# Values with ones between the heads, sums of squares as two 64-column tiles, and another order of output tiles at the end of layer 1

## The edit

There are three parts. The values of layer 1 are stored as 192 columns per tile, head 0, ones, head 1, so that one matmul of 128 columns gives a head's sums in one half of a bank and its denominators in the other; the two heads use banks 4 and 5, the separate matmuls for the denominators are gone, the Ln of ln1 and the product of divide1 are done in two halves, and GpSimd writes the ones once a sequence (ones1). For the room, x's third block is spilled and reloaded too. A sum of squares is made as two tiles of 64 columns, for 256 tokens each, which go to the two halves of a bank's partitions; Ln takes 256 columns, Exp writes its two halves apart, and two copies of VectorE bring each half across. The output tiles of block 2 are no longer split in two parts of four products: they are made at the end of layer 1 with eight products each, 24 output tiles instead of 32 are filler of the last attention pair (19 instead of 27 of them spread over it), and the sums of squares of blocks 0 and 2 come behind six output tiles instead of four.

```diff
@@ -437,7 +437,7 @@
     def spill(self, si, tb):
-        if tb < 2:
+        if tb < 3:
             yield ("spill", (si, tb))
     def downs(self, l, si, part, tb0, tb1):
@@ -469,7 +469,8 @@
         yield from self.release(9)
     def outproj(self, si, part, tb):
-        n = self.take(("ob", 4 * part), 0)
+        n = self.take(("ob", 0))
         for oc in range(8):
             yield ("o1", (si, part, tb, oc), self.bank(), n)
             yield None
@@ -484,7 +485,7 @@
             if slot == 0 and some == (0, 1):
                 yield from self.rest(filler)
-                filler, pieces, done, at = (self.projections(si, j + 1), 36, 0, 0) if j < 7 else (final, 27, 0, 0)
+                filler, pieces, done, at = (self.projections(si, j + 1), 36, 0, 0) if j < 7 else (final, 19, 0, 0)
             for k, gi in enumerate(some):
                 yield ("s1", (si, j, slot, gi), (scored + k) % 2)
             if before is not None:
@@ -492,6 +493,8 @@
                 if before[:3] == (6, 3, (4,)):
                     for tb in (0, 1):
                         yield ("reload", (si, tb))
+                if before[:3] == (7, 3, (0, 1)):
+                    yield ("reload", (si, 2))
             first = self.pt
             for k, gi in enumerate(some):
                 yield ("e1", (si, j, slot, gi), scored % 2, self.pt)
@@ -521,12 +524,14 @@
     def final1(self, si):
-        for tb in (3, 2, 0, 1):
+        for tb in (3, 0, 1):
             yield from self.outproj(si, 0, tb)
-        yield from self.release(4)
     def layer1(self, si):
         self.use_banks(range(8))
+        for g in range(3):
+            for odd in range(2):
+                yield ("ones1", (si, odd, g))
         for g in (2, 1, 0):
             yield from self.tables1(si, 0, g)
         yield from self.rest(self.around(self.projections(si, 0), self.norm(1, si, 3, "act", 3)))
@@ -535,8 +540,8 @@
         self.use_banks(range(8))
         yield from self.rest(self.outproj(si, 1, 0))
         for tb in range(1, 4):
-            yield from self.rest(self.around(self.outproj(si, 1, tb), self.norm(3, si, tb - 1, "act", 4)))
-        yield from self.release(4)
+            yield from self.rest(self.around(self.outproj(si, 2 if tb == 2 else 1, tb), self.norm(3, si, tb - 1, "act", 4 if tb == 2 else 6)))
+        yield from self.release(8)
     def steps(self):
         for tb in range(2):
@@ -597,16 +602,19 @@
         self.Bh = SCR[:, 0:16384].rearrange("p (j r u) -> p j r u", j=8, r=16)
-        XV = self.xT[:, 0:2].rearrange("p b c t -> p (b c t)").bitcast(BF16)
-        odd = [SCR[:, 16384 + 2048 * i:18432 + 2048 * i] for i in range(9)]
-        even = [XV[:, 2048 * i:2048 * i + 2048] for i in range(8)] + [SCR[:, 34816:36864]]
-        self.Q1 = [[s[g].rearrange("p (r u) -> p r u", r=16) for g in range(3)] for s in (even, odd)]
-        self.K1 = [[s[3 + g] for g in range(3)] for s in (even, odd)]
-        self.V1 = [[s[6 + g].rearrange("p (n d) -> p n d", n=16) for g in range(3)] for s in (even, odd)]
+        XV = self.xT[:, 0:3].rearrange("p b c t -> p (b c t)").bitcast(BF16)
+        even = [XV[:, 7168 * g:7168 * g + 7168] for g in range(3)]
+        odd = [SCR[:, 16384 + 7168 * g:23552 + 7168 * g] for g in range(2)]
+        self.Q1 = [[s[:, 0:2048] for s in even], [s[:, 0:2048] for s in odd] + [SCR[:, 30720:32768]]]
+        self.Q1 = [[q.rearrange("p (r u) -> p r u", r=16) for q in s] for s in self.Q1]
+        self.K1 = [[s[:, 2048:4096] for s in even], [s[:, 2048:4096] for s in odd] + [SCR[:, 32768:34816]]]
+        self.V1 = [[s[:, 4096:7168] for s in even], [s[:, 4096:7168] for s in odd] + [XV[:, 21504:24576]]]
+        self.V1 = [[v.rearrange("p (n k d) -> p n k d", n=16, k=3) for v in s] for s in self.V1]
         self.TG = [self.TB[:, 0:1024], self.TB[:, 1024:2048], self.TB[:, 2048:2304]]
         self.DG = [self.D1[:, 0:512], self.D1[:, 512:1024], self.D1[:, 1024:1152]]
-        self.XS = nc.dram_tensor("xs", [2, 128, 8, 512], F32).ap()
+        self.XS = nc.dram_tensor("xs", [3, 128, 8, 512], F32).ap()
         self.pe = Queue(nc.tensor)
         self.act = Queue(nc.scalar)
...
@@ -769,6 +777,13 @@
             pool.wait_ge(self.s_tile, self.newest)
             nc.gpsimd.dma_start(out=self.WD[fi], in_=self.wts[self.wd_index[("d", l, f)]]).then_inc(
                 *self.s_wd[fi].up((l, si, f), 16))
+        elif kind == "ones1":
+            _, (si, odd, g) = step
+            pool.wait_ge(self.s_tile, self.newest)
+            for tb in ((0,), (0, 1), (1, 2))[g] if not odd else (2,) if g == 2 else ():
+                pool.wait_ge(self.s_spill[tb], (si, tb))
+            nc.gpsimd.memset(self.V1[odd][g][:, :, 1, :], 1.0).then_inc(*self.s_pool.up(("ones1", si, odd, g)))
         elif kind == "square" and step[-1] == "pool":
             _, event, tb, c, _ = step
             self.square_waits(pool, event)
@@ -820,8 +835,12 @@
                 self.open_bank(bank)
             pe.wait_ge(*self.square_done[event])
             tb = event[2]
-            nc.tensor.matmul(PS[bank][:, :], self.ONES[:, :], A[:, c, TS[tb]], start=(c == 0), stop=(c == 7)).then_inc(
-                *self.s_tile.up(("sumsq", event)))
+            for half, rows in ((0, slice(0, 64)), (1, slice(64, 128))):
+                t0 = 512 * tb + 256 * half
+                mm = nc.tensor.matmul(PS[bank][rows, 0:256], self.ONES[:, 0:64], A[:, c, t0:t0 + 256], start=(c == 0),
+                                      stop=(c == 7), skip_group_check=True)
+            mm.then_inc(*self.s_tile.up(("sumsq", event)))
             self.A_free[tb] = self.newest_sumsq = ("sumsq", event)
         elif kind in ("q0", "k0", "q1", "k1"):
             event = step[1]
@@ -957,28 +976,28 @@
                 self.open_bank(5)
             pe.wait_ge(self.s_mul, ("m1", event))
             pe.wait_ge(self.s_dve, ("v1", (si, j, g, 3)))
-            prob = [self.PT[:, pt % NPT, hd, :].rearrange("p (r u) -> p r u", r=8) for hd in range(2)]
-            sums, dens = (PS[bank].rearrange("p (r u) -> p r u", r=8) for bank in (4, 5))
-            for i, (tile, _, place, places, lo, hi) in enumerate(tiles):
-                for hd, rows in ((0, slice(0, 64)), (1, slice(64, 128))):
-                    nc.tensor.matmul(sums[rows, place:place + places, lo:hi], self.V1[j % 2][g][:, tile, 64 * hd:64 * hd + 64],
-                                     prob[hd][:, place:place + places, lo:hi], start=(gi == 0 and i == 0),
-                                     stop=(gi == 4 and i == len(tiles) - 1), skip_group_check=True)
-            for hd, rows in ((0, slice(0, 64)), (1, slice(64, 128))):
-                mm = nc.tensor.matmul(dens[rows, :, ulo:uhi], self.ONES[:, 0:64], prob[hd][:, :, ulo:uhi], start=(gi == 0),
-                                      stop=(gi == 4), skip_group_check=True)
+            pe.wait_ge(self.s_pool, ("ones1", si, j % 2, g))
+            for hd in range(2):
+                prob = self.PT[:, pt % NPT, hd, :].rearrange("p (r u) -> p r u", r=8)
+                sums = PS[4 + hd].rearrange("p (r u) -> p r u", r=8)
+                for i, (tile, _, place, places, lo, hi) in enumerate(tiles):
+                    mm = nc.tensor.matmul(sums[:, place:place + places, lo:hi], self.V1[j % 2][g][:, tile, hd:hd + 2, :].rearrange("p k d -> p (k d)"),
+                                          prob[:, place:place + places, lo:hi], start=(gi == 0 and i == 0),
+                                          stop=(gi == 4 and i == len(tiles) - 1), skip_group_check=True)
             mm.then_inc(*self.s_pv.up(("pv", pt)))
             self.s_pv.after["pv1", event] = self.s_pv.count
         elif kind == "o1":
             _, event, bank, n = step
             si, part, tb, oc = event
-            weights(*range(n, n + 4))
-            pe.wait_ge(self.s_dve, ("divide1", (si, 4 * part + 3, 3)))
+            kcs = (range(0, 4), range(4, 8), range(8))[part]
+            weights(*[n + kc for kc in kcs])
+            pe.wait_ge(self.s_dve, ("divide1", (si, kcs[-1], 3)))
             self.open_bank(bank)
-            for kc in range(4):
+            for kc in kcs:
                 mm = nc.tensor.matmul(PS[bank][:, :], RING[:, (n + kc) % NSLOT, 128 * oc:128 * oc + 128],
-                                      self.Bh[:, 4 * part + kc, :, 32 * tb:32 * tb + 32], start=(kc == 0), stop=(kc == 3))
+                                      self.Bh[:, kc, :, 32 * tb:32 * tb + 32], start=(kc == kcs[0]), stop=(kc == kcs[-1]))
             mm.then_inc(*self.s_tile.up(("o1", event)))
             self.newest = ("o1", event)
@@ -999,11 +1018,14 @@
             if r >= 2:
                 act.wait_ge(self.s_dve, self.rstd_done[r - 2])
             out = self.RSTD[:, r % 2, :]
-            nc.scalar.activation(out=out, in_=PS[bank][:, :], func=AF.Ln, bias=self.EPST[:, 0:1],
+            nc.scalar.activation(out=out[:, 0:256], in_=PS[bank][:, 0:256], func=AF.Ln, bias=self.EPST[:, 0:1],
```

(45 more changed lines are left out.)

## What the kernel has to compute

```python
for i in range(DEPTH):                 # DEPTH = 2, D_MODEL = 1024, SEQ = 2048
    h = rmsnorm(x, norm_mix[i])
    if i % 2 == 0:
        x = x + window_gqa_sink(h, w_qkv_a[j], w_out_a[j], sink_a[j])
    else:
        x = x + dilated_mixture_attention(h, w_qkv_b[j], w_out_b[j])
    h = rmsnorm(x, norm_ffn[i])
    x = x + swiglu(h, w_gate[i], w_up[i], w_down[i])
return rmsnorm(x, norm_final)

def rmsnorm(x, g):
    y = x32 * lax.rsqrt(jnp.mean(x32 * x32, axis=-1, keepdims=True) + RMS_EPS)
    return (y * g).astype(x.dtype)

def dilated_mixture_attention(h, w_qkv, w_out):
    # 3 groups (window, dilation) = (128, 1), (512, 4), (2048, 16); 16 heads of 64
    qkv = (h @ w_qkv).reshape(b, s, 3, 3, H_B, HEAD_DIM)
    for gi, (win, dil) in enumerate(DILATED_GROUPS):
        # every dil-th key inside the window, ALiBi bias, softmax numerator and denominator
        o, lse = banded_attention(q, k, v, slopes, dil, win // (2 * dil), BLOCK_B)
    wts = jax.nn.softmax(jnp.stack(lses), axis=0)      # merged by the denominators
    o = jnp.einsum('gbsh,gbshd->bshd', wts, jnp.stack(outs))
    return o.reshape(b, s, H_B * HEAD_DIM) @ w_out
```

## Where the time went without the edit

| | |
|---|---|
| time, median of 3 runs | 3884.42 us |
| the profiled execution: its time | 3882.15 us |
| its span (slowest core) | 3881.1 us |
| TensorE busy | 3769.8 us (97%) |
| VectorE busy | 1509.6 us (39%) |
| ScalarE busy | 1261.0 us (32%) |
| GpSimd busy | 324.5 us (8%) |
| mean granted TensorE clock of the slowest core | 0.995 |

### One profiled run, no edit

The page is one execution under the profiler, slowest core; times in us unless marked ns, Lnnn a source line. Parts: engine busy times, 40 slices in busy tenths (PEclk is TensorE's granted clock), DMA queues, the critical chain, the costliest instruction groups (busy, mean ns, idle before and its releaser), DMA issues.

```text
span 3881.1 us, 70964 instructions; the slowest of 8 cores (3875.5 to 3881.1 us)
## 1 busy us (share of the span) xinstructions
PE 3769.8 (97%) x28480; PEld 1940.4 (50%) x28480; DVE 1509.6 (39%) x2478; ACT 1261.0 (32%) x1862; POOL 324.5 (8%) x546
## 2 busy tenths in 40 slices
PE   7999999999999989999999999999999999899998
PEld 3444444566666644444444444445666666344444
DVE  5672222433334364221467612124343434632214
ACT  5861011234333343101267510122333333421012
POOL 2111010000000000101021110100000000010000
PEclk9999999999999999999999999999999999999999
DMA  5214132121212223414322240421221221233212
GB/s 120 34 23 71 20 55 36 58 34 29 31 29 32 29 63 44 58 21 59 98 88 34 33 68 12 63 49 42 31 31 29 31 31 29 58 55 47 33 25 87
DMA packets 73037, 176.56 MB, mean 45 GB/s; under 512 B 8336, under 2 KB 8336, under 8 KB 70288
## 3 DMA queue, kind: packets, MB, share of 16 engines
q0 software_dynamic: 66816, 121.66, 21.2%
q1 hardware_dynamic: 5904, 50.36, 3.6%
HBM read 268.46 MB, written 25.17 MB: 76 GB/s over the span
## 4 chain that ended last, share of the span: by engine, by line
PE 86%; ACT 6%; DVE 4%; issue 3%; DMA 1%; ACTq 0%; DVEq 0%; SPq 0%
PE ps L903 31%; PE ps L834 18%; PE ps L914 16%; PE ps L930 7%; ACT PT L1059 2%; PE ps L945 2%; PE ps L980 2%; PE ps L965 2%; PE ps L891 2%; DVE A L1121 2%; PE ps L969 1%; PE ps L823 1%; PE ps L861 1%; PE ps L877 1%; PE ps L881 1%
## 5 line engine op out<-in xcount | busy, mean ns | idle before, releaser
L903 PE MATMUL ps<-A,RING 128*128 128x512 bf16 x5632 | 1227.7, 380 | 14.7 <-DVE xT L1169 8.7
L903 PEld LDWEIGHTS ps<-A,RING 128*128 128x128 bf16 x5632 | 552.0, 98 | 688.1 <-issue 31.7
L834 PE MATMUL ps<-A,RING 128*128 128x512 bf16 x3712 | 840.5, 381 | 14.8 <-ACT SCR L1047 3.3
L1086 ACT ACTIVATE PT<-ps 128x512 bf16<-128x512 f32 x352 | 210.0, 597 | 1267.0 <-PE ps L903 1266.9
L1178 DVE TENSOR_TENSOR SCR<-ps,PT 128x512 bf16<-128x512 f32 x352 | 243.1, 691 | 958.3 <-PE ps L903 929.7
L914 PE MATMUL ps<-SCR 128*128 128x512 bf16 x2816 | 611.2, 379 | 0.0
L834 PEld LDWEIGHTS ps<-A,RING 128*128 128x128 bf16 x3712 | 349.4, 98 | 456.6 <-issue 64.6
L1059 ACT ACTIVATE PT<-ps 128x1024 bf16<-128x1024 f32 (+2 forms) x320 | 296.2, 968 | 581.6 <-PE ps L945 581.6
L765 POOL DMA_DIRECT2D RING<-wts x376 | 200.1, 537 | 3149.7 <-PE ps L903 1284.4
L914 PEld LDWEIGHTS ps<-SCR 128*128 128x128 bf16 x2816 | 275.5, 98 | 332.3
L930 PE MATMUL ps<-RING,A 128*128 128x128 bf16 x6144 | 373.1, 222 | 6.3 <-DVE SCR L1199 2.1
(11 more groups left out here) (69 smaller groups left out, 2200.8 us busy)
## 6 DMA issues: line engine op xcount, KB each, us to landing
RING<-wts POOLq DMA_DIRECT2D x376, 256.0 KB, 4.5
SCR<-wts POOLq DMA_DIRECT2D x88, 256.0 KB, 7.6
xT<-xin SPq DMA_DIRECT2D x7, 2048.0 KB, 9.6
xs<-xT SPq DMA_DIRECT2D x4, 2048.0 KB, 6.7
xT<-xs SPq DMA_DIRECT2D x4, 2048.0 KB, 12.2
yout<-xT SPq DMA_DIRECT2D x4, 2048.0 KB, 6.9
yout<-xT SPq DMA_DIRECT2D x16, 512.0 KB, 3.1
xT<-xin SPq DMA_DIRECT2D x4, 512.0 KB, 8.5
```

The source lines that it names most:

```text
L834: mm = nc.tensor.matmul(PS[bank][:, :], unit(n, kc), A[:, kc, TS[tb]], start=(kc == 0), stop=(kc == 7))
L903: mm = nc.tensor.matmul(PS[bank][:, :], unit(u, kc), A[:, kc, TS[tb]], start=(kc == 0), stop=(kc == 7))
L1086: nc.scalar.activation(out=self.SG[:, sg % NPT, :], in_=PS[bg][:, :], func=AF.Silu).then_inc(*self.s_act.up(("silu", sg)))
```

## Expected

TensorE was taken to bound the kernel, busy 97% of the span, with most other work hidden. 3,884 less 35 for sums of squares plus 5 for attention sums, layer 1's end cancelling, gave 3,854 us, range 3,828 to 3,886.

## Measured

Slower: a run takes 1.9% more time than it did.

The changed kernel took 3,956.5 to 3,956.9 us in its undisturbed runs, against 3,883.1 to 3,885.3 us before (median 3,884.4): ratio 1.0187, 95% interval 1.0171 to 1.0203.

The account below looks back on a forecast made before the run.

Parts of the forecast that it names:

- the longer Ln, Exp and division: Last attention units of layer 1: partly open there; with eight output tiles fewer as filler, 5 us lost in all.
- Sums of squares: Norms: 320 matmuls of 512 columns become 640 of 256, run as pairs of about 0.11 us; 35 us saved.
- the copies and the split Exp: Norms: the halved Ln and two copies across partitions were said to be hidden nearly everywhere; no cost was counted.
- Attention sums: Layer 1's attention: denominator matmuls go, but sums no longer run side by side and 1,280 matmuls load full weights; +5 us.
- the columns to be moved stay the same: Layer 1's attention sums: by columns alone, the 64 us saved on denominators is given back by sums following one another.
- Layer 1's end: After layer 1's attention: fewer additions gain 5 us in all, cancelling 5 us lost to less filler and the longer division.
- The rival that was named: Attention sums: weights bind at 61 ns, some 30 us more, plus 15 us of waits; about 3,895 us; no chance given.

Follow-up runs that it names:

- The long chain in the old kernel: The kernel before with only layer 1's Ln and division multiplication each done in two halves of 64 partitions: 3,979.6 us in its profiled run, ratio 1.025.

## Afterwards

### Why the prediction was wrong

It had said 3,854 us, in a range of 3,828 to 3,886 us. The kernel took 3,956.5 us. The main cause of the measured 72 us is the division of the attention of layer 1, which became longer by two halves of 64 partitions and stands in VectorE's fixed order ahead of the copies that free the two filler banks. Moving that division behind two filler tiles, with nothing else changed, took 108 us off, to 3,848 us. Putting only the two-part Ln and division into the kernel before added about 96 us to it (3,979.6 us in its profiled run against 3,883.4, ratio 1.025).

- **The step that failed: that the longer Ln, Exp and division would be open only in the last attention pair, with the loss of filler there 5 us in all.** They were open in every pair. The end of one slot, a quarter of a pair's attention, shows it: TensorE's wait for a filler bank went from 0.35 to 2.05 us, since two halves cost as much each as one whole (Ln 0.59 and 0.60 us, division 1.41 for both and 0.69 us). A pair of heads went from 83.01 to 89.06 us. With the division moved it is 81.25 us. Of these 7.8 us, 5.9 are idle time and 1.9 are the same instructions at a lower granted clock (0.98 and 1.00; busy 81.35 and 79.43 us). From the first table exponentials of layer 1's attention to the last, both sequences together, it was 1,312.1 us before, 1,393.3 in the change and 1,284.9 with the division moved. In the last pair the forecast was too small as well: the sums waited 22.2 us for the division there, in both sequences together. With one Ln left out and the division in one piece 11.5 us of that were left, and with the two-part Ln and division alone in the kernel before there were none, so the other parts of the change have a share in it; that the fewer filler tiles open it is likely and was not tried. The trace of before already held the sign: TensorE waited 0.2 to 0.4 us at a time for these copies, 11.2 us in all. A wait this small already said that there was no slack behind it.
- **Sums of squares: 35 us less was predicted, none was measured.** With that part alone the kernel took 3,886 us, ratio 1.0007. Each half goes through 64 columns of the array for 256 tokens, and the two run side by side. The streams gave 30 us (0.74 us for each of 40 norms), near what was expected. That the copies and the split Exp would be hidden nearly everywhere failed: idle time rose by 17 us, and the busy time fell by only 13 of the 30 us, which fits the slightly lower granted clock (0.991 instead of 0.995).
- **Attention sums: 5 us more was predicted; they became cheaper.** With the division moved, a pair's TensorE work is 79.43 us against 81.27 us before, 1.84 us less, and from the first tables to the last it is 26 us less for both sequences (631.2 us each against 644.4). The forecast held that the columns to be moved stay the same, and added 5 us for the 1,280 matmuls of 64 columns, with 61 ns, the pace at 128 columns, as the bound. Sixteen of them took 0.48 us, 30 ns each. The weights of 128 columns did not bind. One stretch of the sums took 1.03 us with the separate matmuls for the denominators and 0.93 us in the change. Why the old form cost more was not tried.
- **Layer 1's end: gains and losses of 5 us were to cancel.** From the last tables to the first product of the gates it took 100.4 us before (1,378.0 to 1,478.4) and 93.5 us in the change (1,420.0 to 1,513.5) in the first sequence, and 101.7 and 94.6 us in the second, so 7 us a sequence were gained, 14 in all, cheaper sums of the last pair included. The additions' wait fell from 11.3 to 2.7 us a sequence, and the division's was about 11 us, larger than thought, but the stage was shorter.

The stretches of the profiled executions add up: 81.3 us more from the first tables to the last, 14.0 us less from there to the gates, and 7.4 us more in the rest of the span, where 32 of the 40 norms lie and 35 us less had been forecast for all of them. That is the 74.7 us by which the span grew; 72 us is the difference of the times. How the 7.4 us come about was not followed. The rival that was named, weights that bind the sums and would give 3,895 us, was not what happened. The time lay beyond it for another reason: waits behind the longer division were in that rival, with 15 us, and only for the last attention pair.

### What to carry to other kernels

Before an instruction is split, look at what stands behind it in its engine's queue, and not only at who reads its result: a split across partitions cost a whole instruction for each half here, and everything behind it started later. If another engine already waits a few tenths of a microsecond for something behind it, the delay is paid in full: at the slot's end the copies started 1.57 us later (3.39 against 1.82 us behind the table's multiplication), and TensorE waited 1.70 us longer. And if a longer chain can't be avoided, move its consumer in the order behind the work that frees buffers: that alone made a loss of 72 us into a gain of 36 us here.

### What the runs showed of the hardware

The clock. In the changed kernel most waits of 2 us left the clock alone, but some did not. TensorE's timeline, two equal groups of 64 matmuls after nearly equal waits, and the windows over their starts (the granted clock is the third number from the end):

```profile
938.95 3.74 PE L949 MATMUL ps<-RING,A 128*128 128x128 bf16 x64 [1.90 <-DVE xT L1238]
...
962.31 5.59 PE L949 MATMUL ps<-RING,A 128*128 128x128 bf16 x64 [1.96 <-DVE xT L1231]
```

```profile
937.00:941.00 4.00, 2.10 (x38) 2.08 (x38) 2.34 (x4) 0.00 (x0) 0.00 (x0) 1.00 0.00 0
...
961.00:965.00 4.00, 2.69 (x31) 2.72 (x32) 1.73 (x3) 0.00 (x0) 0.42 (x1) 0.76 0.48 66
965.00:969.00 4.00, 4.00 (x70) 3.83 (x69) 1.38 (x2) 0.67 (x1) 0.00 (x0) 0.81 0.00 0
```

The second group ran partly at the lower level (1.2 instead of 2.4 GHz) and took 5.59 instead of 3.74 us. The long chain in the old kernel had 6.8 us of idle time a pair at a clock of 1.00, the change 7.7 us at 0.98; what tips it was not tried.

Full weights and few columns. Matmuls with 128 columns of weights and 64 moving columns ran at 30 ns each. The Trainium skill, "TensorE: Matmul & The Clock Gate", section "Back-to-back issue gap", gives an issue floor of about 25 ns for up to 64 columns, and the trace comes near it. The section "LDWEIGHTS (loading the stationary operand)" of the same page of the Trainium skill has columns / 1.2 ns for a weight load, which by an estimate from that page is 107 ns for 128 columns. At 30 ns a matmul, each with its own load, the trace does not agree with that as a pace, and the measurement decides. The same page of the Trainium skill, section "Weight-path perf modes — Fast Weight Load (FWL) and DoubleRow", has a faster load of full 128-column weights that are not FP32, about 2x as measured there; by an estimate from that page it is some 53 ns, which is still above 30. Nor is it a matter of full weights alone: before the change, sixteen matmuls with 64 columns of weights took 0.27 us as pairs side by side, 17 ns each, where columns / 1.2 gives 53 ns by an estimate from the page. Which load was at work is not shown by any run here.

Halves on 64 partitions are no cheaper than a whole on 128: ScalarE's Ln of 512 elements took 0.59 us on 64 partitions and 0.60 us on 128; VectorE's division 689 ns as the mean of a half, 0.69 us for the whole.
